# Hybrid attention block on eight cores: squares summed over features by TensorE, input-projection jobs in three PSUM bank pairs, modulation rows in two banks

## The edit

The squares no longer go through GpSimd. ScalarE squares two feature tiles at a time, and a new job `("sq", m)` for each round lets four matmuls with `ones` write the sums over 128 features as four groups of 32 equal rows into one PSUM bank (two tiles, each in two halves of 384 tokens). VectorE adds those 384 columns into `sq_rows`; the job `rms` spreads them with a selection matrix `sq_sel` (1 in one row of each group that belongs to a half). Jobs take their banks in turn from three pairs (0 to 5), and a job waits for the one three before it. The modulation rows and `ckv` rows keep two banks (6, 7) in place of four, so a row waits for the reading of the row two before it. In the plan, `job` is the first stage of its step on VectorE; `h` goes one step later, and the two `h_lo` of a round and the two splits stand one to a step in place of two to a step; the jobs have a fixed step each; `consts` moves from step 88 to 72. The diff with one line of context:

```diff
@@ -36,2 +36,3 @@
 UNIT = 1024
+SQ = TOK // 2
 PAIRS = HEADS // 2
@@ -106,4 +107,10 @@
 KPE_JOB, CKV_JOB = 4, 5
-JOBS = [(m, i) for m in range(ROUNDS) for i in range(8)]
-JOBS.insert(48, ("rms", 0))
+JOB0 = 11
+X_BEFORE = {1: 0, 5: 1, 11: 2, 18: 3, 25: 4, 31: 5, 36: 6, 40: 7}
+JOB_STEP = {(m, i): JOB0 + 11 * (8 * m + i) // 6 for m in range(ROUNDS) for i in range(8)}
+
+for _g, _m in X_BEFORE.items():
+    JOB_STEP["sq", _m] = max(2 * _g + 6, JOB0 - 1)
+JOB_STEP["rms", 0] = JOB_STEP["sq", ROUNDS - 1] + 6
+JOBS = sorted(JOB_STEP, key=lambda x: JOB_STEP[x])
 JOB_NO = {x: j for j, x in enumerate(JOBS)}
@@ -111,3 +118,2 @@
 N_JOBS = len(JOBS)
-JOB0 = 11
 
@@ -115,4 +121,3 @@
 def job_step(m, i):
-    j = JOB_NO[m, i]
-    return JOB0 + 11 * j // 6
+    return JOB_STEP[m, i]
 
@@ -127,3 +132,4 @@
 
-X_BEFORE = {1: 0, 5: 1, 11: 2, 18: 3, 25: 4, 31: 5, 36: 6, 40: 7}
+for _m, _i in JOBS:
+    plan(job_step(_m, _i), "job", JOB_NO[_m, _i], dve=1)
 for _g, _m in X_BEFORE.items():
@@ -148,8 +154,8 @@
 for _m in range(ROUNDS):
-    _s = last_unit("scale", _m) + 2 * (_m > 0)
+    _s = last_unit("scale", _m)
     plan(_s, "shift_cols", _m)
     for _k in (2 * _m, 2 * _m + 1):
-        plan(_s, "h", _k)
-        plan(_s, "h_lo", _k, dve=_m > 0)
-    for _kind, _free in (("ksv", KPE_JOB - 1), ("ckv", 7)):
+        plan(_s + 3 * (_m > 0), "h", _k)
+        plan(_s + (4 + _k % 2) * (_m > 0), "h_lo", _k)
+    for _kind in KV_KINDS:
         _u = AT[_kind, 0, _m]
@@ -157,7 +163,5 @@
             plan(_u, "ckv_row", _m, dve=_m > 0)
-        plan(_u - 1 if _m < 2 else max(_u - 3, job_step(_m - 2, _free) + 2), "split", _u)
+        plan(_u, "split", _u, dve=_m > 0)
 plan(AT["ksv", 0, 0] + 1, "kpe_w")
-plan(88, "consts")
-for _m, _i in JOBS:
-    plan(job_step(_m, _i), "job", JOB_NO[_m, _i], dve=1)
+plan(72, "consts")
 _s = job_step("rms", 0)
@@ -244,2 +248,6 @@
 
+
+for _x in DVE_AT.values():
+    _x.sort(key=lambda x: x[0] != "job")
+
 TB_STAGES = ("row_bc", "v_T", "kpe_rope", "ckv_F", "swa_probs", "qn_T", "qpe_T", "swa_values", "qabs", "mla_probs", "mla_out", "gate_bc", "m_T")
@@ -302,3 +310,4 @@
         rstd = at("rstd", 90.5, [P, TOK + KB_MLA])
-        sq_sum = at("sq_sum", 93.75, [P, TOK])
+        sq_rows = at("sq_rows", 93.75, [P, SQ])
+        sq_sel = at("sq_sel", 95.25, [P, 2, P])
         e_gate = at("e_gate", 93.75, [P, 4 * OWN])
@@ -399,3 +408,3 @@
         const_made, silu_exp, silu_made, silu_ready = sems("const_made silu_exp silu_made silu_ready")
-        squared, sq_added, x_root, x_rstd, scale_ready, own_ready = sems("squared sq_added x_root x_rstd scale_ready own_ready")
+        squared, sq_sel_made, x_root, x_rstd, scale_ready, own_ready = sems("squared sq_sel_made x_root x_rstd scale_ready own_ready")
         row_ready, col_ready, col_out, shift_in, h_hi, h_lo = sems("row_ready col_ready col_out shift_in h_hi h_lo")
@@ -435,3 +444,3 @@
 
-            return 4 + ROT_NO[kind, c] % 4
+            return 6 + ROT_NO[kind, c] % 2
 
@@ -466,3 +475,3 @@
 
-            return 2 * (j % 2)
+            return 2 * (j % 3)
 
@@ -520,10 +529,2 @@
                         g.tensor_tensor(l, r, f(h), ALU.subtract).then_inc(lo_pool, 1)
-                    elif stage == "x":
-                        for k in (2 * i, 2 * i + 1):
-                            g.wait_ge(squared, k + 1)
-                            if k:
-                                g.wait_ge(sq_added, k)
-                                g.tensor_tensor(sq_sum[:, :], sq_sum[:, :], sq[:, k % 2, :], ALU.add).then_inc(sq_added, 1)
-                            else:
-                                g.tensor_copy(sq_sum[:, :], sq[:, 0, :]).then_inc(sq_added, 1)
 
@@ -542,4 +543,4 @@
                         pe.wait_ge(silu_ready, 1)
-                        if ROT_NO[kind, c] >= 4:
-                            pe.wait_ge(*row_read(*ROT[ROT_NO[kind, c] - 4]))
+                        if ROT_NO[kind, c] >= 2:
+                            pe.wait_ge(*row_read(*ROT[ROT_NO[kind, c] - 2]))
                     wait_raw(u)
@@ -553,4 +554,4 @@
                     bank = row_bank("ckv", a)
-                    if ROT_NO["ckv", a] >= 4:
-                        pe.wait_ge(*row_read(*ROT[ROT_NO["ckv", a] - 4]))
+                    if ROT_NO["ckv", a] >= 2:
+                        pe.wait_ge(*row_read(*ROT[ROT_NO["ckv", a] - 2]))
                     pe.wait_ge(col_out, ROW_NO["shift", a] + 1)
@@ -589,11 +590,20 @@
                 (m, i), b = JOBS[j], job_banks(j)
-                if j >= 2:
-                    pe.wait_ge(kv_out, j - 1)
-                if m == "rms":
-                    pe.wait_ge(sq_added, KT)
+                if j >= 3:
+                    pe.wait_ge(kv_out, j - 2)
+                if m == "sq":
+
+                    pe.wait_ge(squared, i + 1)
                     pe.wait_ge(const_made, 1)
-                    mm(ps[:, b, :], ones[:, :], sq_sum[:, 0:N], start=True, stop=True)
-                    mm(ps[:, b + 1, 0:CTX], ones[:, :], sq_sum[:, N:TOK], start=True, stop=True)
+                    for p in range(4):
+                        ins_ = mm(ps[32 * p:32 * p + 32, b, 0:SQ], ones[:, 0:32], sq[:, p // 2, p % 2 * SQ:p % 2 * SQ + SQ], start=True, stop=True)
+                    ins_.then_inc(kv_full, 1)
+                    return
+                if m == "rms":
+                    pe.wait_ge(kv_out, JOB_NO["sq", ROUNDS - 1] + 1)
+                    pe.wait_ge(sq_sel_made, 4)
+                    mm(ps[:, b, 0:SQ], sq_sel[:, 0, :], sq_rows[:, :], start=True, stop=True)
+                    mm(ps[:, b, SQ:N], sq_sel[:, 1, :], sq_rows[:, 0:N - SQ], start=True, stop=True)
+                    mm(ps[:, b + 1, 0:CTX], sq_sel[:, 1, :], sq_rows[:, N - SQ:SQ], start=True, stop=True)
                     for t in range(KB_MLA):
-                        ins_ = mm(ps[:, b + 1, CTX + t:CTX + t + 1], sq_sum[:, t * P:t * P + P], ones[:, 0:1], start=True, stop=True)
+                        ins_ = mm(ps[:, b + 1, CTX + t:CTX + t + 1], sq_rows[:, t % 3 * P:t % 3 * P + P], sq_sel[:, t // 3, 0:1], start=True, stop=True)
                     ins_.then_inc(kv_full, 1)
@@ -872,6 +882,6 @@
                         act.wait_ge(x_in[i], 16)
-                        for k in (2 * i, 2 * i + 1):
-                            if k >= 2:
-                                act.wait_ge(sq_added, k - 1)
-                            act.activation(sq[:, k % 2, :], x[:, k, 0:TOK], ACT.Square).then_inc(squared, 1)
+                        if i:
+                            act.wait_ge(kv_full, JOB_NO["sq", i - 1] + 1)
+                        act.activation(sq[:, 0, :], x[:, 2 * i, 0:TOK], ACT.Square)
+                        act.activation(sq[:, 1, :], x[:, 2 * i + 1, 0:TOK], ACT.Square).then_inc(squared, 1)
                         act.copy(own[:, 2 * i:2 * i + 2, :], x[:, 2 * i:2 * i + 2, OWN0:OWN0 + OWN])
@@ -1088,3 +1098,3 @@
 
-            dve.memset(ps[:, 4:8, :].rearrange("p b n -> p (b n)"), 0.0)
+            dve.memset(ps[:, 6:8, :].rearrange("p b n -> p (b n)"), 0.0)
             tt(silu_c.rearrange("p k v -> p (k v)"), silu_e.rearrange("p k v -> p (k v)"), cT.rearrange("p k v -> p (k v)"), ALU.mult).then_inc(silu_ready, 1)
@@ -1102,2 +1112,8 @@
 
+                        n = edge(dve.memset(sq_sel[:, :, :].rearrange("p h n -> p (h n)"), 0.0))
+                        after(n)
+                        for p in range(4):
+                            q = slice(32 * p, 32 * p + 32)
+                            dve.tensor_copy(sq_sel[q, p % 2, :], pair[q, 0:1].broadcast_to([32, P])).then_inc(sq_sel_made, 1)
+
                         n = edge(dve.memset(sel[:, :, :, :].rearrange("p h v n -> p (h v n)"), 0.0))
@@ -1166,2 +1182,9 @@
                             ts(rstd[:, :], two_banks(job_banks(i))[:, 0:TOK + KB_MLA], 1.0 / D, EPS, ALU.mult, ALU.add).then_inc(kv_out, 1)
+                        elif m == "sq":
+                            src = ps[:, job_banks(i), 0:SQ]
+                            if j:
+                                dve.wait_ge(kv_out, JOB_NO["sq", j - 1] + 1)
+                                tt(sq_rows[:, :], src, sq_rows[:, :], ALU.add).then_inc(kv_out, 1)
+                            else:
+                                dve.tensor_copy(sq_rows[:, :], src).then_inc(kv_out, 1)
                         else:
@@ -1195,2 +1218,3 @@
                         dve.wait_ge(tb_full, TB_NO[stage, 0] + 1)
+                        dve.wait_ge(qs_roped, sum(("qs_out", c) in DVE_AT[v] for v in DVE_AT if v < u for c in range(2)))
                         tt(k_rot[0:64, :], tb[0:64, 0:N], sin[0:64, :], ALU.mult).then_inc(tb_free, 1)
@@ -1215,2 +1239,3 @@
                             dve.wait_ge(ks_roped, i)
+                            dve.wait_ge(qs_roped, 1)
                         rc = slice(WIN0, SEQ)
@@ -1233,2 +1258,4 @@
                     elif stage == "qs_out":
+                        if i == 0:
+                            dve.wait_ge(ks_roped, 1)
```

(21 more changed lines are left out.)

## The program it belongs to

```python
shift, scale, gate = split(silu(c) @ w_ada + b_ada, 3)          # modulation, and the same with c_ctx
h   = rmsnorm(x, norm_g) * (1 + scale) + shift                  # x: 512 latent + 256 context tokens, D = 2048
h_c = rmsnorm(ctx, norm_g) * (1 + scale_c) + shift_c
c_q, c_kv, k_pe, gate_a, q_s, k_s, v_s, gate_b, mg_a, mg_b = split(h @ w_in + b_in)
q_mla = rmsnorm(c_q, qn_g) @ w_uq;  kv = rmsnorm(c_kv, kvn_g) @ w_ukv
a = dense_attention(q_mla, kv, k_pe) * silu(gate_a)             # latent + context keys
b = windowed_attention(q_s, k_s, v_s, sink) * silu(gate_b)      # |i-j| <= 128, + context keys
out = (sigmoid(mg_a) * (a @ w_ba) + sigmoid(mg_b) * (b @ w_bb)) @ w_o
return rmsnorm(x + gate * out, final_g)
```

## The kernel as it stood

| | |
|---|---|
| time, median of 3 runs | 638.88 us (637.77 to 639.81) |
| the profiled execution: its time, its span | 640.99 us, 639.4 us |
| spans of the eight cores | 632.6 to 639.4 us |
| mean granted TensorE clock | 0.935 to 0.941 |
| TensorE busy | 515.1 us, 81% |
| VectorE busy | 296.7 us, 46% |
| ScalarE busy | 141.3 us, 22% |
| GpSimd busy | 55.0 us, 9% |
| DMA | 174.58 MB, mean 273 GB/s |

### One profiled run, no edit

How to read it: one execution, slowest core, us unless ns; L and a number is a source line. 1 busy time by engine, 2 the same in 40 slices (tenths; PEclk the granted TensorE clock), 3 DMA queues, 4 the chain that set the end, 5 groups by cost and what they waited for, 6 DMA issues and landing times.

```text
span 639.4 us, 8995 instructions; the slowest of 8 cores (632.6 to 639.4 us)
## 1 busy us (share of the span) xinstructions
PE 515.1 (81%) x3052; PEld 285.2 (45%) x3052; DVE 296.7 (46%) x469; ACT 141.3 (22%) x257; POOL 55.0 (9%) x36
## 2 busy tenths in 40 slices
PE   1599939597949898799987778699999999876662
PEld 0166626364726566455433434345645556222110
DVE  1246273727372536634467566634345304742313
ACT  0413210304040303011146635311124100000001
POOL 0244040404060100100000000000000000000000
PEclk9999969889988989799888799989999999989997
DMA  8999979959974977568469779889999999999991
GB/s 236 322 341 340 325 253 275 319 189 293 318 250 140 308 239 249 180 230 257 144 216 302 256 241 288 268 270 323 330 340 311 326 305 290 274 341 340 343 316 36
DMA packets 25790, 174.58 MB, mean 273 GB/s; under 512 B 3153, under 2 KB 3473, under 8 KB 6034
## 3 DMA queue, kind: packets, MB, share of 16 engines
q1 hardware_dynamic: 24098, 166.79, 79.6%
q10 hardware_dynamic: 1648, 7.21, 3.9%
HBM read 173.46 MB, written 0.52 MB: 272 GB/s over the span
## 4 chain that ended last, share of the span: by engine, by line
PE 55%; DMA 17%; DVE 13%; issue 6%; ACT 6%; SPq 1%; ACTq 0%; DVEq 0%
DMA raw<-in_stream 17%; PE ps L580 16%; PE ps L628 12%; PE ps L617 6%; PE ps L547 5%; PE ps L682 3%; PE ps L693 3%; DVE lo L1160 2%; DVE lo L1161 2%; PE ps L707 1%; PE ps L789 1%; PE ps L809 1%; PE ps L623 1%; PE ps L665 1%; DVE e_gate L1249 1%
## 5 line engine op out<-in xcount | busy, mean ns | idle before, releaser
L580 PE MATMUL ps<-raw,own 128*64 128x512 f32 x480 | 121.6, 634 | 0.8 <-ACT cq_F L933 0.8
L628 PE MATMUL ps<-w,hi 128*128 128x512 f32 x192 | 70.1, 450 | 31.9 <-DVE kpe_acc L1171 19.8
L547 PE MATMUL ps<-raw,small 128*2 128x256 f32 x768 | 57.9, 408 | 21.5 <-DMA raw<-in_stream 21.5
L628 PEld LDWEIGHTS ps<-w,hi 128*128 128x128 f32 x192 | 39.1, 215 | 50.3 <-issue 42.5
L617 PE MATMUL ps<-hi,w 128*128 128x290 f32 x256 | 56.4, 312 | 2.4 <-DVE k_raw L1171 2.4
L580 PEld LDWEIGHTS ps<-raw,own 128*64 128x64 f32 x480 | 31.2, 143 | 53.3 <-issue 51.2
L1171 DVE TENSOR_TENSOR ckv<-ps,ckv 128x1024 f32<-128x1024 f32 x21 | 25.7, 1223 | 56.2 <-PE ps L628 56.2
L617 PEld LDWEIGHTS ps<-hi,w 128*128 128x128 f32 x256 | 41.2, 191 | 16.1 <-issue 16.1
L870 ACT COPY ada_rows<-ps 128x256 f32<-128x256 f32 x24 | 8.9, 369 | 175.4 <-PE ps L547 175.4
L580 PE MATMUL ps<-raw,m_F 128*64 128x512 f32 x128 | 31.0, 601 | 17.9 <-DMA raw<-in_stream 17.9
L628 PE MATMUL ps<-w,lo 128*128 128x512 f32 x96 | 41.3, 430 | 0.0
(11 more groups left out here) (250 smaller groups left out, 728.8 us busy)
## 6 DMA issues: line engine op xcount, KB each, us to landing
raw<-in_stream SPq DMA_DIRECT2D x151, 1024.0 KB, 9.0
x<-in_x SPq DMA_DIRECT2D x8, 772.0 KB, 10.3
w_uk<-in_w_uk ACTq DMA_DIRECT2D x1, 2048.0 KB, 12.8
w_uv<-in_w_uv ACTq DMA_DIRECT2D x1, 2048.0 KB, 14.8
bias_bc<-in_bias_bc ACTq DMA_DIRECT2D x15, 128.0 KB, 7.7
blob<-in_blob SPq DMA_DIRECT2D x1, 640.0 KB
kpe_raw<-in_w_kpe SPq DMA_DIRECT2D x1, 512.0 KB, 15.5
x_own<-in_x_own ACTq DMA_DIRECT2D x1, 512.0 KB, 11.1
```

Source lines behind the costliest of these rows:

```text
L547: ins_ = mm(ps[32 * k:32 * k + 2, bank, 0:MC], silu_c[:, 4 * a + k, :], raw[:, u % RAWS, k * MC:k * MC + MC], start=a == 0, stop=a == 3)
L580: ins_ = mm(ps[row:row + OWN, bank, :], tokens[:, k, :], raw[:, u % RAWS, k % 2 * N:k % 2 * N + N], start=k < 2, stop=k >= 2 * UNITS_OF[ki ...
L628: ins_ = mm(ps[:, b + t, :], h[x_part][:, rows], wk[:, w_part, kk * N:kk * N + N], start=kk == 0 and n == 0, stop=kk == 1 and n == 2)
```

## On the chip

Run time went down by 4.9%.

The changed kernel took 607.39 us (median of 4 runs, 606.07 to 609.52), the kernel before beside it 638.45 us: ratio 0.9514, 95% interval 0.9482 to 0.9546, so 31 us faster. The profiled execution took 607.34 us, with spans of 595.7 to 605.8 us and granted clocks of 0.955 to 0.968.

A forecast was written before the change was run, and what follows sets the result against it. The prediction took the rounds to be bound by TensorE waiting for banks VectorE had not read. Its sum, -35.8 + 10 + 4 - 3, gave about -25 us; with some 2 us taken by the stream, 616 us, range 602 to 632.

The forecast's parts named there:

- 2 us for the stream: Over the whole kernel: some 2 us of the forecast gain of about 25 us was expected to be taken by the stream.
- What bounds the rounds: Rounds, 80 to 280 us: bound neither by the stream nor an engine at full work; TensorE stands before jobs with unread banks.
- the 35.8 us of the prediction: TensorE's seven waits before jobs, 80 to 280 us, up to 10.0 us long; nearly all 35.8 us expected to go.
- The reason it gave: Once a round VectorE works through low parts and splits in one block, with the evictions behind it.
- That the third pair of banks helps: Jobs in the rounds: a third pair lets TensorE run one job further ahead; no separate size given.
- The price of two row banks: Each round's first shift unit waits for the last gate row's reading, behind a 1.22 us eviction: 1.5 us times seven, 10 us.
- the way to a slower kernel: VectorE lags at row banks by 6 us or more in seven rounds, 42 us; about 647 us, chance of slower 0.06.
- The added matmuls: Eight new jobs, 32 matmuls of 384 columns on TensorE: 3.6 us worked out, 4 us put in the sum.
- The added evictions: VectorE's evictions of 384 columns for the new jobs: 0.46 us each by width, running beside the added TensorE work.
- The clock: Granted clock, 0.86 with gaps and 1.00 without, should come back in part with fewer gaps: 3 us gained.

## Looking back

### Why the prediction was right, and what each part of the change was worth

The prediction was 616 us, with 602 to 632 us as its range: 25 us of gain by its sum, less 2 us for the stream. Measured were 607.4 us, ratio 0.9514 (0.9482 to 0.9546). The main cause of the gain is the spreading: one loop of the plan that puts the low parts of the tokens and the splits of the weights one to a step, where VectorE had them in one block in front of the evictions that free TensorE's banks. Made alone in the kernel before, it brought 599.8 us, ratio 0.9396 (0.9351 to 0.9441), and the waits before jobs fell from 38.2 to 3.3 us. The changed kernel with only that spreading undone took 623.2 us, against 609.5 and 611.5 us for the changed kernel on that chip. Moving the squares off GpSimd, alone, was worth about 1% (ratio 0.9888, 0.9832 to 0.9944), and the bank change was a loss once the order was new: the changed kernel with the old banks took 601.6 us, ratio 0.9366 (0.9336 to 0.9397).

**What bounds the rounds: right.** The prediction said that TensorE waits for PSUM banks that VectorE has not read, not for the stream. TensorE's waits before jobs between 80 and 280 us were 38.2 us before (the 35.8 us of the prediction and one of 2.4 us for `k_raw` that it left out), and none is left in the changed kernel. The reason it gave was the order in VectorE's queue, and the trace of the kernel before shows it: an eviction stood behind a wait for ScalarE's split, four low parts of together 6.2 us and a second split, the latter two from 183.1 to 190.0 us. What the prediction did not see is how long VectorE stood idle in that block for ScalarE: 19.4 us in five waits from 80 to 280 us. Spread alone, this wait was 0.7 us; with the block put back into the changed kernel it was 18.5 us.

**That the third pair of banks helps: wrong beside the new order.** The prediction counted it as one of two causes. With the new order and only two pairs no wait before a job was over 1 us, and the time was lower. The third pair does help a reader that is late: with the squares on TensorE and the old order, the kernel took 629.0 us with three pairs and two row banks (627.4 to 630.7) and 636 us with the old banks (631.4 to 639.7), on one chip. It did nothing for a reader that is no longer late. The bank change alone, with GpSimd's sums and the old order, was not measured.

**The price of two row banks: right in size.** It was put at 1.5 us for each of seven rounds, 10 us: the first shift unit waits for the last gate row. Measured from 50 to 280 us: 10.3 us in six waits, none over 2.9 us. (1.6 us more at the first own projection are not of the row banks: they stand as well in both kernels with four row banks and evictions first, and not with evictions last.) So the way to a slower kernel that the prediction named, 6 us or more in each round, was not taken. The eviction in front of that reading was a large part of the cause, as said: with evictions behind the other stages of their step the wait was 2.2 us and the kernel took 601.8 us. But in the two longest waits more stood in front, lengthened beside GpSimd: before the one of 2.9 us at 88 us a pair of low parts of 1.65 and 1.35 us, the eviction of 1.21 us and a split; before the one of 2.2 us at 145 us the eviction and a split of 1.63 us. So two parts of the change, evictions first and two row banks, hurt each other, and each alone could have been left out with profit.

**The added matmuls: put too small, by a miscount.** The prediction worked out 3.6 us for the sums of squares, 32 matmuls, at 75 ns for each of 768 matmuls of 256 columns, scaled by width, and put 4 us in the sum; they were busy 7.4 us. The 768 are records of the trace, and a matmul of this kind stands there as two: the program issues four for each of 96 units, which is 384, and its 32 sums of squares stand as x64. With 64 records the same working gives 64 x 75 ns x 384/256 = 7.2 us. So scaling by width was right, and the count was half of what it had to be. The added evictions, put at 0.46 us each, took 0.56 us.

**The clock: too small.** 3 us were expected back from a higher granted clock. The matmuls of the `ckv` jobs, the same number of the same shape, were busy 70.1 + 41.3 = 111.4 us before and 65.1 + 39.0 = 104.1 us after, those of `kpe` 18.6 and 17.3 us: 8.6 us. Most of it lies in the jobs behind the stalls: those at 90, 126, 160 and 191 us took 5.11, 5.46, 4.34 and 5.46 us in the kernel before, where the same job takes 2.98 us in a busy stretch. The granted clock of the stretch from 120 to 160 us rose from 0.86 to 0.96 of 2.4 GHz, and from 191 to 197 us, right behind a stall, it had been 0.53, near the lower of its two levels. The Trainium skill ("TensorE: Matmul & The Clock Gate", section "What's actually happening") has the engine at 1.2 GHz after it has been idle and at 2.4 GHz once it is busy again; the trace agrees, with nearly twice the time for the job behind a wait of 8.8 us.

**The sum, with measured terms.** -38.2 us of waits before jobs, +11.9 us of waits at the row banks and at the first own projection, +7.4 us of added matmuls, -8.6 us from the clock: -27.5 us. The own projections begin 31.2 us earlier (240.2 us instead of 271.4 us). Until then TensorE was idle 62.9 us before and 33.5 us after. Of these 29.4 us the waits above are 26.3 us, and the other 3.1 us are waits that shrank beside them: for ScalarE's copies of the rows (2.2 to 0.7 us), for a split by GpSimd (1.0 us to none) and for the stream (21.5 to 20.9 us). The last 1.8 us are busy time, of which the matmuls and the clock above give 1.2 us. Behind the rounds nothing was given back: the span is 33.6 us shorter. The 2 us that the prediction let the stream take were not seen. That the forecast came within 9 us owes something to luck: the costs (the matmuls by 3.4 us, the waits for VectorE's reading of rows by 1.9 us) were put 5.3 us too small in all, which made up for part of the clock and the waits before jobs, put 8.0 us too small.

**GpSimd and VectorE in each other's way: not in the prediction.** In the kernel before, a low part of 512 columns had a median of 1.69 us; in the changed one it is 0.75 us. The same instruction, in the changed kernel (VectorE, start us and us), while GpSimd subtracts its share of a weight split from 83.14 us on:

```profile
82.35 0.74 DVE L1176 SCALAR_TENSOR_TENSOR lo<-x,small,hi 128x512 fp32r<-128x512 f32 x1
83.01 0.48 DVE L1177 SCALAR_TENSOR_TENSOR lo<-x,small,hi 128x256 fp32r<-128x256 f32 x1
83.41 1.65 DVE L1176 SCALAR_TENSOR_TENSOR lo<-x,small,hi 128x512 fp32r<-128x512 f32 x1
84.98 1.35 DVE L1177 SCALAR_TENSOR_TENSOR lo<-x,small,hi 128x256 fp32r<-128x256 f32 x1
86.25 1.21 DVE L1194 TENSOR_TENSOR ckv<-ps,ckv 128x1024 f32<-128x1024 f32 x1
```

```profile
83.14 2.90 POOL L529 TENSOR_TENSOR w<-raw,w 128x448 fp32r<-128x448 f32 x2 [24.73 <-ACT w L851]
```

The first pair ran before GpSimd's two instructions or in their first 0.35 us and took 0.74 and 0.48 us, the second beside them 1.65 and 1.35 us. The Trainium skill ("SBUF — State Buffer", section "Who interferes with whom") says that a VectorE operation with two inputs in SBUF contends with a GpSimd operation that reads SBUF. The trace agrees: the low parts have two SBUF inputs and lengthen by about 0.9 us each, while no eviction of 1024 columns added to `ckv`, with one input in PSUM, took over 1.23 us in either kernel (mean 1223 ns before, 1220 ns after). But this was not the main cause: with the squares off GpSimd and the old order, the low parts were short in the median, and the time was still 636 us; with the sums on GpSimd and the low parts spread it was 599.8 us. Spreading moved the low parts of 512 columns and GpSimd's work apart, so that none of them took over 0.77 us there:

```profile
L1160 DVE SCALAR_TENSOR_TENSOR lo<-x,small,hi x16: 743/746/764, 29.0 to 220.4; 128x512 fp32r<-128x512 f32 x16
```

It did not end the meeting: a low part of 256 columns still took up to 2.08 us there, and VectorE's splits had a mean of 1.18 us where they had 0.89 us before. Where the sums did cost something was at the tight row banks: the changed kernel with the squares put back took 617.96 us, and its waits there were 18.6 us instead of 10.3 us.

What stays open: which of the three moves in the loop counts most (`h` a step later, low parts apart, splits later) was not taken apart. The 8 to 10 us that the changed kernel lies above the new order alone go with the banks and not with the squares: with the new order and the old banks the kernel took 601.6 us with the squares on TensorE and 601.25 us with GpSimd's sums, on two chips, while the squares were worth some 8 to 11 us beside two row banks. Why nothing of the squares' gain is to be seen beside the old banks was not looked into further.

### What to carry to other kernels

When TensorE waits for PSUM banks, look first at what stands in front of the late eviction in the reader's queue, and among it at waits for a third engine; moving that work a step later can be worth more than another buffer (here 39 us for one loop of the plan). A change of several parts should be timed part by part: here one part gave more than the whole, and the bank change cost 6 to 9 us beside it, though it had gained some 7 us with the old order. Banks for the one stage are taken from another, and the reading that frees the scarcer ones must then come first, not the larger one. And a price worked out from a row of the profile must count what the row counts: 768 records there were 384 matmuls of the program.

### What the runs showed of the hardware

VectorE's two-input operations in SBUF took 1.65 us instead of 0.74 us beside a GpSimd subtraction, and even one of 8 columns, 0.16 us by itself, took up to 1.13 us in the kernel before; evictions from PSUM showed nothing of it. A job of 12 matmuls behind an idle stretch of 8.8 us took 5.46 us instead of 2.98 us, so that this stall cost some 2.5 us more than its own length. Four f32 matmuls of 384 columns in four groups of 32 columns of the array took hardly longer together than one f32 matmul of 384 columns over the whole array, so they overlapped almost fully. The one, then the four, in the changed kernel (start us and us; each matmul is two records):

```profile
196.68 0.81 PE L604 MATMUL ps<-sq_rows,sq_sel 128*128 128x384 f32 x2
```

```profile
188.03 0.85 PE L598 MATMUL ps<-sq,ones 128*32 128x384 f32 x8
```
